# Two-layer trunk with 32 routed experts: the last expert block's rows added by one-hot products, one modulation page left in routing

## The diff under test

1. The rows of the last static block (35) are not scattered. VectorE leaves them in `YLAST`; TensorE adds them to the tile read back by `spread`: an identity product of the tile's second half and a product of the block's 64-seat halves with a one-hot matrix `HOT` (seat by token), both into the same PSUM pair. Zeros are scattered into that block's places at the start of the phase, and `HOT` is made from a list of token numbers while block 35 waits for its weights.
2. The rows are read back into the third slots, which are free after block 33 or so, as soon as the scatters of blocks up to 34 have landed.
3. After layer 0, the four chunk pairs are turned in two groups, since two PSUM pairs hold spread tiles. At the end, sums and final norm alternate by tile, and the final gain and the stores are issued by SyncE behind the five tiles.
4. Seven modulation pages go through the attention loop, one every three units and in two alternating slots; one is left in routing. Two more expert pages are loaded ahead of routing.

```diff
-        YB = [scr(2 * D * i, 2 * D) for i in range(NT)]
-        GF = SQ[:, 516:516 + D]
+        YB = [scr(THIRD + 2 * D * i, 2 * D) for i in range(NT)]
+        GF = scr(THIRD + 2 * D * NT, D)
+        YLAST = SQ[:, 516:1028]
+        HOT = scr(14960, TOK)
...
-                  (1, ada(1, 4)), (1, ada(1, 5)), (1, ada(1, 6)), (1, ada(1, 7)), (1, ada(1, 8)),
-                  (4, ada(1, 9)), (7, ada(1, 10)), (8, ada(1, 11))],
+                  (1, ada(1, 4)), (0, ada(1, 5)), (1, ada(1, 6)), (0, ada(1, 7)), (1, ada(1, 8)), (0, ada(1, 9)), (1, ada(1, 10)),
+                  (4, ada(1, 11))],
                  [(0, mix("in_o", 0)), (1, mix("in_o", 1)), (2, mix("in_o", 3)), (3, mix("out_o", 0)), (0, mix("in_o", 2)),
                   (1, mix("out_o", 1))]]
         LATE = [("ada", 1, c) for c in range(4, 12)]
-        IN_ATTENTION = 5
+        IN_ATTENTION = 7
         LATE_ORDER = [(what, m) for m in range(IN_ATTENTION) for what in ("products", "pick")]
-        LATE_ORDER += [("products", 5), ("products", 6), ("pick", 5), ("products", 7), ("pick", 6), ("pick", 7)]
+        LATE_ORDER += [("products", 7), ("pick", 7)]
...
-                    late_page(0)
+                    for m in range(IN_ATTENTION):
+                        late_page(m)
                     page_free(sp, owners[0])
                     load(0, 0, 0)
-                    for m in range(1, IN_ATTENTION):
-                        late_page(m)
                     page_free(sp, owners[1])
                     load(0, 0, 1)
                     sp.wait_ge(sig("cat_u"), HC)
                     for i in range(2):
                         sp.wait_ge(sig("raw_stored", i), 16 * ((IN_ATTENTION + 1 - i) // 2))
-                    late_page(5)
+                    late_page(7)
                     page_free(sp, ("av", NU - 1))
                     sp.wait_ge(sig("outputs_stored"), 32)
-                    late_page(6)
-                    late_page(7)
+                    load(2, 2, 1)
+                    load(2, 2, 2)
                     page_free(sp, owners[2])
                     load(0, 0, 2)
                     page_free(sp, owners[3])
...
-                    for m, st, kind in ((5, 1, 1), (6, 2, 1), (7, 2, 2)):
-                        page_free(sp, LATE[m])
-                        load(st, st, kind)
+                    page_free(sp, LATE[7])
+                    load(1, 1, 1)
...
-                total = [sp.value_load(NSC[0:1, par:par + 1], min_val=16 * PAIRS, max_val=16 * PAIRS + 8 * OVER) for par in range(2)]
+                total = [sp.value_load(NSC[0:1, par:par + 1], min_val=16 * (PAIRS - par), max_val=16 * (PAIRS - par) + 8 * OVER) for par in range(2)]
                 for par in range(2):
                     sp.wait_ge(sig("scattered", l, par), total[par])
+                sp.wait_ge(sig("zeros_out"), 16 * (l + 1))
             for t in range(NT):
                 expert_rows(1, t)
+            sp.dma_start(GF, a["g_final"].partition_broadcast(128)).then_inc(sig("final_gain"), 16)
+            for t in range(NT):
+                sp.wait_ge(sig("y_final"), t + 1)
+                dst = out["y_sample"][0, 128 * t:128 * (t + 1), :] if t < 4 else out["y_prompt"][0]
+                sp.dma_start(dst, X[:, t, :]).then_inc(sig("outputs_stored"), 16)
+            sp.wait_ge(sig("outputs_stored"), 16 * (2 + NT))
 
...
-                    late_out(5)
-                    late_out(6)
+                    late_out(7)
+                    for i in range(2):
+                        pool.wait_ge(sig("raw_stored", i), 16 * 4)
...
-                    late_out(7)
-                    for i in range(2):
-                        pool.wait_ge(sig("raw_stored", i), 16 * 4)
...
+                link(pool.memset(HOT[:, 0:512], 0.0))
+                pool.indirect_dma_start(y_dram, bass.IndirectOffsetOnAxis(IDX[:, NBLK + NSTAT - 1:NBLK + NSTAT], 0), HOT[:, 0:512], None,
+                                        bounds_check=4 * TOK - 1, oob_is_err=False).then_inc(sig("zeros_out"), 16)
                 scatter(0, 0, None)
                 gather(3, 1, 2)
                 scatter(1, 1, None)
+                pool.wait_ge(sig("zeros_out"), 16 * (l + 1))
+                pool.dma_start(HOT, a["const_tokens"].partition_broadcast(128)).then_inc(sig("tokens_loaded"), 16)
                 with nc.Fori(1, PAIRS - 1, engines=(POOL,)) as it:
                     for par in range(2):
...
-                scatter(NSTAT - 1, 1, 16 * (PAIRS - 1))
+                pool.sem_inc(sig("scatter_rows_set", l), 1)
...
-                    late_rows(5)
-                    late_rows(6)
-                    late_row(5)
-                    late_rows(7)
-                    late_row(6)
...
-                    if before is not None:
+                    if before is not None and before is not False:
                         dve.wait_ge(scattered[par], before)
-                    tt(YR[par], bank(C_, par), GS[par], ALU.mult).then_inc(sig("y_ready", l), 1)
+                    rows = YLAST if before is False else YR[par]
+                    tt(rows, bank(C_, par), GS[par], ALU.mult).then_inc(sig("y_ready", l), 1)
+
+                def last_hot():
+
+                    token, token_i = small[:, 108:109], small[:, 109:110].bitcast(i32)
+                    link(ts(token_i, IDX[:, NBLK + NSTAT - 1:NBLK + NSTAT], 2, None, ALU.logical_shift_right))
+                    link(dve.tensor_copy(token, token_i))
+                    dve.wait_ge(sig("tokens_loaded"), 16 * (l + 1))
+                    ts(HOT, HOT, token, None, ALU.is_equal)
 
                 dve.wait_ge(sig("rows_back", 5), 64 * (l + 1))
                 slot_table(l)
                 body(0, 0, None)
                 body(1, 1, None)
-                with nc.Fori(1, PAIRS, engines=(DVE,)) as it:
+                with nc.Fori(1, PAIRS - 1, engines=(DVE,)) as it:
                     for par in range(2):
                         body(2 * it + par, par, 16 * it)
+                body(NSTAT - 2, 0, 16 * (PAIRS - 1))
+                last_hot()
+                body(NSTAT - 1, 1, False)
                 nb = dve.value_load(NBK[0:1, 0:1], min_val=0, max_val=OVER)
                 with nc.Fori(0, OVER // 2, engines=(DVE,)) as it:
                     with dve.If(nb > 2 * it):
                         body(2 * it + NSTAT, 0, 16 * it + 16 * PAIRS)
                         with dve.If(nb > 2 * it + 1):
-                            body(2 * it + (NSTAT + 1), 1, 16 * it + 16 * PAIRS)
...
-                m, part = (i - 1) // 4, (i - 1) % 4
+                m, part = i // 3, i % 3
...
             def combine(l, t, halves=(0, 1)):
                 if 0 in halves:
                     dve.wait_ge(sig("tile_in", t), 16 * (l + 2))
                     link(tt(X[:, t, :], X[:, t, :], YB[t][:, 0:D], ALU.add))
                 if 1 in halves:
-                    tt(X[:, t, :], X[:, t, :], YB[t][:, D:], ALU.add).then_inc(sig("combined", l), 1)
+                    dve.wait_ge(sig("rows_spread"), NT * l + t + 1)
+                    tt(X[:, t, :], X[:, t, :], PB[t % 2][:, :], ALU.add).then_inc(sig("combined", l), 1)
...
-                combine(0, 4, (0,))
+                combine(0, 4)
                 inverse(3)
-                for pair in (B_, D_):
+                for pair in (D_, B_):
                     take(dve, "hS", pair)
                     for k in (2 * pair, 2 * pair + 1):
                         ins = ts(hT[:, k, 0:NS], bank(pair, k % 2), SC1[:, 1, k, 0:1], MOD[:, 1, k, 0:1], ALU.mult, ALU.add)
                     took(ins, "hS", pair)
...
             experts(1)
-            for t in range(NT):
-                combine(1, t)
-
-            dve.wait_ge(sig("final_gain"), 16)
-            for t in range(NT):
-                inverse_root(t)
-                stt(X[:, t, :], X[:, t, :], rstd[:, t:t + 1], GF, ALU.mult, ALU.mult).then_inc(sig("y_final"), 1)
+            for t in range(NT + 1):
+                if t < NT:
+                    combine(1, t)
+                if t == 1:
+                    dve.wait_ge(sig("final_gain"), 16)
+                if t:
+                    inverse_root(t - 1)
+                    stt(X[:, t - 1, :], X[:, t - 1, :], rstd[:, t - 1:t], GF, ALU.mult, ALU.mult).then_inc(sig("y_final"), 1)
...
+            def spread(l, t):
+
+                if t >= 2:
+                    pe.wait_ge(sig("combined", l), t - 1)
+                pe.wait_ge(sig("tile_in", t), 16 * (l + 2))
+                p = PB[t % 2]
+                for h in range(2):
+                    mm(p[:, 512 * h:512 * h + 512], ident, YB[t][:, D + 512 * h:D + 512 * h + 512], start=True, stop=False)
+                if t == 0:
+                    pe.wait_ge(sig("y_ready", l), NSTAT)
+                for h in range(2):
+                    seats = slice(CAP * h, CAP * (h + 1))
+                    ins = mm(p[:, 512 * h:512 * h + 512], HOT[seats, 128 * t:128 * (t + 1)], YLAST[seats, :], start=False, stop=True)
```

(88 more changed lines are left out.)

27 lines of the change are left out of this document (7 added, 20 removed).

## What the kernel has to compute

```
def run_trunk(x, cond, p, rope, ctx_k, ctx_v):
    for i in range(DEPTH):                       # DEPTH = 2
        mod = (cond @ p['w_ada'][i] + p['b_ada'][i])[:, None, :]
        sh1, sc1, g1, sh2, sc2, g2 = jnp.split(mod, 6, axis=-1)
        h = rmsnorm(x, p['g_norm1'][i]) * (1 + sc1) + sh1
        m = even_mixer(h, ...) if i % 2 == 0 else odd_mixer(h, ...)
        x = x + g1 * m
        h = rmsnorm(x, p['g_norm2'][i]) * (1 + sc2) + sh2
        y = hmoe(h, ...)                         # top-1 group, top-2 of its 8 experts
        x = x + g2 * y
    return rmsnorm(x, p['g_final']), new_k, new_v

def hmoe(x, ...):                                # blocks of tokens of one expert each
    hid = silu(xblk @ w_g[e]) * (xblk @ w_u[e])
    yb = hid @ w_d[e]
    y = segment_sum(yb * row_w[:, None], row_tok)   # each token gets the sum of its two experts
```

## Baseline

| what | before |
|---|---|
| time, median of 3 runs (lowest, highest) | 1759.44 us (1757.55, 1762.16) |
| the profiled execution's own time | 1752.78 us |
| its span | 1750.9 us |
| PE / DVE / ACT / POOL busy | 88% / 35% / 15% / 15% |
| mean granted TensorE clock | 0.977 |
| HBM traffic over the span | 314 GB/s |
| chain that ended last: SP queue / PE / DMA | 18% / 38% / 15% |

### Profiler output for the unedited kernel

The page is one execution under the profiler, slowest core; times in us unless marked ns, Lnnn a source line. Parts: engine busy times, 40 slices in busy tenths (PEclk is TensorE's granted clock), DMA queues, the critical chain, the costliest instruction groups (busy, mean ns, idle before and its releaser), DMA issues.

```text
span 1750.9 us, 19846 instructions
## 1 busy us (share of the span) xinstructions
PE 1535.3 (88%) x6774; PEld 706.6 (40%) x6774; DVE 611.3 (35%) x1186; ACT 253.1 (14%) x505; POOL 254.9 (15%) x391
## 2 busy tenths in 40 slices
PE   4999898989889999989897599999999999898881
PEld 2445444545433333333232355545433333333330
DVE  2399635743612222212121430334522222122215
ACT  3110024631110000000000310012000000000002
POOL 0024020000112121212111200000121211111110
PEclk9999999999999999999999799999999999999996
DMA  9745253380889999999997810254899999999995
GB/s 351 263 172 188 97 192 108 116 306 36 343 336 419 419 419 420 420 420 420 420 419 320 320 49 12 102 223 161 313 420 419 418 418 420 420 420 420 419 420 226
DMA packets 119112, 534.23 MB, mean 305 GB/s; under 512 B 18617, under 2 KB 19442, under 8 KB 68610
## 3 DMA queue, kind: packets, MB, share of 16 engines
q1 hardware_dynamic: 95984, 493.43, 70.0%
q0 software_dynamic: 12544, 21.21, 3.3%
q10 hardware_dynamic: 10514, 18.63, 3.0%
HBM read 522.60 MB, written 27.36 MB: 314 GB/s over the span
## 4 chain that ended last, share of the span: by engine, by line
PE 38%; SPq 18%; DMA 15%; DVE 3%; issue 3%; ACT 2%; ACTq 0%; POOLq 0%; DVEq 0%
SPq L509 18%; PE psum_pair_B L1881 13%; DMA scratch<-w_up 8%; PE psum_pair_C L1903 7%; PE psum_pair_A L1758 4%; PE psum_pair_B L1758 4%; DMA weight_ring<-w_up 3%; PE psum_pair_C L1805 3%; PE psum_pair_D L1805 3%; DMA scratch<-modulation_rows 1%; PE psum_pair_D L1890 1%; DMA scratch<-expert_rows 1%; DVE scratch L1429 1%; PE psum_pair_D L1798 1%; ACT scratch L965 1%
## 5 line engine op out<-in xcount | busy, mean ns | idle before, releaser
L1881 PE MATMUL psum_pair_B<-weight_ring,gates_by_token 128*64 128x512 f32 x1408 | 315.5, 597 | 25.0 <-DMA weight_ring<-w_up 21.4
L1429 DVE TENSOR_TENSOR scratch<-psum_pair_B,scratch 128x256 f32<-128x256 f32 x72 | 30.6, 425 | 513.1 <-ACT scratch L965 513.1
L1881 PE MATMUL psum_pair_B<-scratch,gates_by_token 128*64 128x512 f32 x896 | 199.3, 593 | 10.4 <-DMA scratch<-w_up 10.4
L1881 PEld LDWEIGHTS psum_pair_B<-weight_ring,gates_by_token 128*64 128x64 f32 x1408 | 112.9, 138 | 220.1 <-issue 196.5
L1903 PE MATMUL psum_pair_C<-weight_ring,scratch 128*64 128x512 f32 x704 | 160.8, 597 | 25.0 <-issue 22.6
L756 POOL DMA_INDIRECT expert_rows<-scratch,scatter_rows x72 | 73.6, 1023 | 717.5 <-DVE scratch L1441 717.5
L965 ACT ACTIVATE scratch<-psum_pair_B 128x256 f32<-128x256 f32 x72 | 27.7, 384 | 842.1 <-PE psum_pair_B L1881 842.1
L1758 PE MATMUL psum_pair_A<-scratch,weight_ring 128*128 128x128 f32 (+1 forms) x512 | 144.6, 441 | 4.8 <-DVE scratch L1480 2.8
L1758 PE MATMUL psum_pair_B<-scratch,weight_ring 128*128 128x128 f32 (+1 forms) x512 | 141.9, 435 | 0.0
L1881 PEld LDWEIGHTS psum_pair_B<-scratch,gates_by_token 128*64 128x64 f32 x896 | 74.8, 137 | 130.1 <-issue 119.0
L1523 DVE SCALAR_TENSOR_TENSOR weight_ring<-weight_ring,params 128x655 f32<-128x655 f32 x120 | 117.0, 975 | 4.9
(11 more groups left out here) (382 smaller groups left out, 1437.9 us busy)
## 6 DMA issues: line engine op xcount, KB each, us to landing
weight_ring<-w_gate SPq DMA_DIRECT2D x88, 1024.0 KB, 27.3
weight_ring<-w_up SPq DMA_DIRECT2D x88, 1024.0 KB, 28.1
weight_ring<-w_down SPq DMA_DIRECT2D x88, 1024.0 KB, 28.1
weight_ring<-w_ada SPq DMA_DIRECT2D x22, 2048.0 KB, 8.9
scratch<-w_up SPq DMA_DIRECT2D x40, 1024.0 KB, 27.8
scratch<-w_down SPq DMA_DIRECT2D x40, 1024.0 KB, 27.6
scratch<-w_gate SPq DMA_DIRECT2D x40, 1024.0 KB, 26.5
weight_ring<-w_in_e SPq DMA_DIRECT2D x5, 2048.0 KB, 12.8
```

The lines of the kernel that those rows point to most:

```text
L1881: ins = mm(PB[B_][CAP * q:CAP * (q + 1), 512 * par:512 * par + 512].rearrange("p (u n) -> p u n", u=2), XGT[par][:, at:at + CAP], w[:, :, ...
```

## A guess before measuring

At both ends of the expert phases the path was taken as a serial chain: last product, last rows, scatter, read-back, sums. Gains 6 + 5.5 + 4.5 - 1.5 = 14.5 us led to 1745 us, range 1737 to 1754.

## On the chip

The edit cost 0.87% of the run time.

The kernel with the change takes **1774.85 us** (median; 1773.72 to 1776.37), the kernel before 1759.60 us (1757.55 to 1762.16) beside it: ratio 1.0087, 95% interval 1.0066 to 1.0108. It is 15 us slower; 1745 us were forecast.

The account below looks back on a forecast made before the run.

Parts of the forecast that it names:

- The step that failed: Ends of both expert phases: of VectorE's read-back waits of 8.60 and 9.81 us, about 1 us stays for tile 0's one-hot product.
- A gain of 6 us after layer 0 and of 5.5 us after layer 1: Ends of both expert phases: earlier read-back gains 6 us of the 8.60 us wait and 5.5 us of the 9.81.
- A tile's products: Spread at both ends: four 512-column products a tile take about 3.6 us of TensorE, more than the two sums' 1.23 us.
- the wait for the final gain: End after layer 1: the final gain lands behind five tiles, about 4 us late.
- The routing term: Layer 0's routing, where the turn waited 5.02 us for the gather: one modulation page instead of three gives about 4.5 us.
- 1.5 us of charge in attention: Attention: the two modulation pages moved there mostly fit idle TensorE time; 1.5 us is charged.
- The rival that was named: Both ends: clock falls to 0.50, five spreads of 7.2 us each set the ends, near 1762 us; slower given 0.06.

## Review

### Why the prediction was wrong

**The main cause.** After the last expert product of each layer, TensorE passes a loop over further expert blocks: 4 rounds of 6 conditionals, none entered with this input. Before the change this time was hidden, since nothing that TensorE did next was wanted before the rows had been scattered, read back and normed. The change puts the one-hot products behind that loop, and every sum behind the one-hot products. TensorE then stood 18.70 us after layer 0 and 17.63 us after layer 1, on the path that sets the end. Shown by runs: with one conditional round the whole loop the stand fell to 3.97 and 4.35 us and the kernel took 1751.34 us instead of 1774.85; with the loops left out on both TensorE and VectorE there was no stand, and the kernel took 1743.69 us. One conditional round each of these loops in the kernel before changed nothing (1760.09 against 1757.96 us, ratio 1.0005, 0.9988 to 1.0023).

**The step that failed.** Of VectorE's waits of 8.60 and 9.81 us for the read-back tiles, the prediction let "about 1 us" stay "for the one-hot product of tile 0". It priced that product by its own length, as if TensorE could begin it as soon as the last rows were scaled; it had no term for when TensorE's own program would get to it. In place of 1 us, VectorE waited 14.99 us for that product after layer 0 and 15.07 us after layer 1, behind 7.58 and 5.39 us in which it passed a loop of its own. Tile 0's second sum started 23.8 us (978.30 less 954.51) and 21.7 us (1751.34 less 1729.65) after the end of the last rows. Without the loops VectorE waited 1.16 us for the product, and the sum started after 2.3 us, in both layers. A gain of 6 us after layer 0 and of 5.5 us after layer 1 became a loss of 16.8 and 9.7 us: 46.56 us from the last rows to layer 1's first mixer product against 29.79, and 43.94 us from the last rows to the end against 34.24.

**What was right at the ends.** The read-back did come a block sooner: VectorE's first sum no longer waited for a DMA. Without the loops the ends gave 4.65 and 7.05 us (25.14 and 27.19 us), close to the 6 and 5.5 that were forecast. A tile's products, priced at 3.6 us, then took 2.98 us (from 953.02 to 956.00), and the wait for the final gain, put at about 4 us, was 2.51 us.

**The routing term was too small.** 4.5 us less 1.5 us of charge in attention were counted. The pages alone, on the kernel before, gave 9.75 us by medians (1748.21 against 1757.96; ratio 0.9944, 0.9923 to 0.9964). Layer 0's routing, from router product to first expert product, was 5.8 us shorter with the whole change and 7.0 us with the pages alone; the router product itself came 1.3 and 4.6 us later. So the rows show 4.5 and 2.5 us of net gain, and not 9.75: the two profiled executions, of before and of the pages alone, lie only 2.55 us apart (1752.78 and 1750.23). Where the rest of the 9.75 us lies is open.

**The sum.** In the two profiled executions the kernel with the change was 5.4 us earlier at the last rows of layer 0, lost 16.8 us, lost 0.9 us between the ends and lost 9.7 us: 22.0 us. Of these, 6.8 us are owed to the profiled execution of before, which took 1752.78 us where the median is 1759.60; 15.25 us were measured by medians.

Without the loops, the ends gave 11.7 us and layer 1 took 7.5 us back: the stretch between the two ends took 735.17 us against 727.67. Of that, 4.3 us lie between layer 1's first expert product and its last rows (475.4 us against 471.1). In that execution TensorE stood still twice more, once before one block's gate and up products and once after the first six of their 32 instructions:

```profile
1456.57 2.89 PE L1903 MATMUL psum_pair_B<-weight_ring,gates_by_token 128*64 128x512 f32 x6 [2.92 <-issue]
...
1462.05 8.93 PE L1903 MATMUL psum_pair_B<-weight_ring,gates_by_token 128*64 128x512 f32 x26 [2.59 <-issue]
```

The stands are 5.5 us, and the 32 instructions took 11.8 us instead of 7.1, with the granted clock at 0.50 from 1460 to 1466 us. The weight pages had more time to land meanwhile, so that all waits ahead of such products in this phase add up to 17.2 us, against 16.6 before. What stayed is the slower products, about 4.7 us. At the start of each of the two stands one packet came on an instruction queue. Why they fell on that block, and whether other executions had them, is open, and so are the other 3 us.

**The rival that was named, the clock at 0.50 during the spreads, was a companion and not the cause.** Stretches of the kernel with the change (us; busy PE, PEld, DVE, ACT, POOL; granted clock; DMA share; GB/s):

```profile
965.00:972.00 7.00, 0.00 (x0) 0.00 (x0) 0.00 (x0) 0.00 (x0) 0.00 (x0) 0.50 1.05 386
972.00:978.00 6.00, 5.59 (x8) 1.69 (x8) 0.00 (x0) 0.00 (x0) 0.00 (x0) 0.50 1.05 387
978.00:985.00 7.00, 6.32 (x18) 2.14 (x16) 5.34 (x6) 4.98 (x8) 0.00 (x0) 0.96 0.76 280
```

While TensorE stood idle the granted clock was at the lower of its two levels, and it stayed there for the first spread only. After layer 0 the identity products of tile 0 took 3.78 us and its one-hot products 2.08 us; where TensorE had not stood still they took 1.98 and 1.13 us. So the low clock cost about 2.8 us there, and 1.7 us after layer 1 (3.68 us against 1.98). The rival course had supposed it for all five tiles, at 7.2 us each, setting both ends. It was put near 1762 us; by its own words, both gains at the ends gone and the routing terms kept, it comes to 1756.4 us (1759.4 - 4.5 + 1.5). With one conditional round TensorE's loop the first spread still ran at the lower level (3.78 us), and the kernel was faster than before all the same.

**What of the loop costs.** With the 24 conditionals kept and their bodies cut to one wait each, the stand was 7.64 and 7.51 us and the kernel took 1759.78 us. So of the 18.7 us some 11 hang on the length of the bodies that are jumped over, and 7.6 are left for reading the count, 24 short conditionals and the loop's own branches. With one conditional round the long bodies 4 us remain; that kernel still makes one jump over all of them, so its 4 us are not a part of the 7.6. The Trainium skill ("Runtime: NRT & Kernel Launch", Instruction fetch mechanics) says that a taken branch whose target lies outside the fetched window stalls until that page of instructions has come. The runs agree with it in kind: with long bodies three packets came on an instruction queue during each stand, with one conditional round them one and two, with short bodies none; in the kernel before, two after its last product. That TensorE waited for just these packets isn't shown.

The trace of the kernel before held the warning, though not the price. Between the last expert product and TensorE's next work it shows nothing but a long wait for the normed tiles, after layer 0 this one:

```profile
977.43 0.69 PE L1739 MATMUL psum_pair_A<-square_consts,weight_ring 128*128 128x128 f32 x2 [18.33 <-ACT weight_ring L859]
```

Only the program says that a loop of 24 conditionals is passed in that time. The question to ask was what else stands in an engine's program ahead of the place to which new work is moved.

### What to carry to other kernels

When work is moved to an engine that used to wait at that point, read that engine's program up to that point: control flow that passed unseen under the old wait is on the path now, and neither its conditionals nor its jumps have rows of their own. Put one conditional round a loop that is usually empty: here that was worth 23.5 us (1774.85 to 1751.34), against nothing in the kernel before. Two parts of a change that touch different phases are best timed apart; here one gave 9.75 us, and the other lost more than that.

### What the runs showed of the hardware

- Passing conditionals that are not entered took longer the longer their bodies were. TensorE's loop of 24 held it 18.70 us with bodies of a whole block's products and 7.64 us with bodies of one wait: 0.78 and 0.32 us for each conditional, with the read of the count and the loop's own branches, which were not timed apart. The Trainium skill ("Advanced Engine Details and Errata", Control Flow Timing) gives about 108 ns for a compare-and-branch. Both shares lie above it, and no run here times a single one.
- The 11 us between the two loops, over the three instruction packets that came with the long bodies only, make about 3.7 us a packet. This is an estimate that puts all of the difference on the packets. The two stands in the middle of layer 1's expert phase, with one packet each, were 2.92 and 2.59 us.
- VectorE shows the same kind of cost: its loop of 10 rounds, none entered, took 7.57 us before its first sum after layer 0 and 5.37 us after layer 1; with one conditional round it 0.83 and 0.19 us were left.
- One conditional over the whole loop still held TensorE 3.97 to 4.35 us; how that splits into the read of the count and the jump was not measured.
